# The head of a decoder block on eight cores: sums of squares on TensorE, weight pieces in one request, x's later phases held back

**Trace summary.** How to read it: one execution, slowest core, us unless ns; L and a number is a source line. 1 busy time by engine, 2 the same in 40 slices (tenths; PEclk the granted TensorE clock), 3 DMA queues, 4 the chain that set the end, 5 groups by cost and what they waited for, 6 DMA issues and landing times.

```text
span 1872.6 us, 26106 instructions; the slowest of 8 cores (1865.4 to 1872.6 us)
## 1 busy us (share of the span) xinstructions
PE 1821.0 (97%) x9526; PEld 939.3 (50%) x9526; DVE 645.7 (34%) x1000; ACT 354.0 (19%) x598; POOL 532.2 (28%) x562
## 2 busy tenths in 40 slices
PE   4999999999999999999999999999999999999996
PEld 3888556544444444444444444444444444444665
DVE  6522355422222221234213321322232132224677
ACT  5323002111111113320000000000000000026555
POOL 1577512111211124441221122012112211247332
PEclk9999999999999999999999999999999999999998
DMA  9644545433344339776345433634543454331413
GB/s 245 119 82 71 94 70 97 91 72 68 68 85 92 72 70 194 153 119 119 56 89 90 66 72 68 102 57 72 98 68 72 76 90 68 68 68 19 84 68 113
DMA packets 60364, 165.80 MB, mean 89 GB/s; under 512 B 8912, under 2 KB 23376, under 8 KB 60240
## 3 DMA queue, kind: packets, MB, share of 16 engines
q0 software_dynamic: 36720, 133.71, 41.9%
q1 hardware_dynamic: 23520, 30.42, 5.3%
HBM read 285.14 MB, written 8.39 MB: 157 GB/s over the span
## 4 chain that ended last, share of the span: by engine, by line
PE 88%; SPq 7%; DMA 2%; DVE 2%; issue 1%; ACT 0%; DVEq 0%; POOLq 0%; ACTq 0%
PE bank L394 58%; PE bank L598 16%; PE bank L579 6%; PE bank L647 5%; SPq L1354 5%; PE bank L427 2%; SPq L1348 2%; DMA big<-wflat 1%; DMA big<-x_ph 1%; DVE big L1295 1%; DMA big<-big 0%; DVE big L1300 0%; ACT big L1048 0%; DVE big L1314 0%; SPq L1338 0%
## 5 line engine op out<-in xcount | busy, mean ns | idle before, releaser
L394 PE MATMUL bank<-big 128*128 128x512 bf16 (+6 forms) x6308 | 1249.4, 358 | 18.5 <-DMA big<-wflat 9.3
L394 PEld LDWEIGHTS bank<-big 128*128 128x128 bf16 (+1 forms) x6308 | 622.2, 99 | 623.0 <-issue 26.5
L598 PE MATMUL bank<-big 128*128 128x512 bf16 x1408 | 318.3, 379 | 1.3 <-DVE big L1254 1.3
L703 POOL DMA_DIRECT2D big<-wflat x253 | 139.0, 555 | 360.5 <-PE bank L394 306.5
L819 POOL TENSOR_TENSOR big<-big 128x512 f32<-128x512 f32 x88 | 111.2, 1263 | 446.8 <-ACT big L1002 446.8
L598 PEld LDWEIGHTS bank<-big 128*128 128x128 bf16 x1408 | 137.7, 98 | 167.6 <-issue 1.7
L1002 ACT ACTIVATE big<-big 128x512 f32<-128x512 f32 x88 | 55.4, 629 | 785.7 <-DVE big L1267 785.7
L1279 DVE TENSOR_TENSOR big<-big,bank 128x512 f32<-128x512 f32 x192 | 132.0, 688 | 168.7 <-PE bank L394 168.6
L1270 DVE TENSOR_TENSOR big<-bank,big 128x512 bf16<-128x512 f32 x88 | 60.9, 692 | 243.1 <-PE bank L394 232.6
L1267 DVE TENSOR_TENSOR big<-bank,big 128x512 f32<-128x512 f32 x88 | 60.9, 692 | 233.3 <-PE bank L598 233.1
L647 PE MATMUL bank<-big 128*128 128x384 bf16 (+1 forms) x768 | 119.0, 308 | 1.2 <-DVE big L1279 1.2
(11 more groups left out here) (106 smaller groups left out, 786.9 us busy)
## 6 DMA issues: line engine op xcount, KB each, us to landing
big<-wflat POOLq DMA_DIRECT2D x254, 512.0 KB, 7.0
big<-x_ph SPq DMA_DIRECT2D x16, 528.0 KB, 20.7
big<-x_res SPq DMA_DIRECT2D x16, 512.0 KB, 4.3
out<-big SPq DMA_DIRECT2D x8, 768.0 KB, 3.5
big<-big SPq DMA_DIRECT2D x128, 16.5 KB, 3.9
big<-big SPq DMA_DIRECT2D x128, 16.0 KB, 3.1
out<-big SPq DMA_DIRECT2D x4, 512.0 KB, 3.6
big<-taps SPq DMA_DIRECT2D x1, 576.0 KB, 34.8
```

Source lines behind the costliest of these rows:

```text
L394: r = e.matmul(out, lhsT=l, rhs=rh, start=(i == 0), stop=(i == n - 1))
L598: r = e.matmul(bank[tt][:, :], lhsT=w[:, kc, :], rhs=hg(kc)[:, half[tt]], start=(kc == 0), stop=(kc == 15))
L703: e.dma_start(out=slots[SLOT_OF[i]], in_=w_d[:, i * SLOT:(i + 1) * SLOT]).then_inc(d_w[SLOT_OF[i]], 16)
```

**Timings so far.**

- time, median of 3 runs: 1869.53 us (1869.15 to 1869.6)
- the profiled execution: time: 1874.2 us
- its span on the slowest core (core 6): 1872.6 us (other cores from 1865.4)
- busy over the span: TensorE, VectorE, ScalarE, GpSimd: 97%, 34%, 19%, 28%
- TensorE busy in 0:10, 10:20, 20:30, 30:40, 40:50, 50:60 us: 0.00, 4.93, 7.58, 7.58, 4.07, 10.00 us
- granted clock in the same stretches: 1.00, 1.00, 1.00, 1.00, 0.55, 0.94
- DMA engines' busy share in them: 0.78, 0.99, 1.00, 1.00, 0.91, 0.88
- VectorE busy in 30:40, 40:50, 50:60, 60:70 us: 9.20, 4.04, 7.44, 7.28 us
- 16 bf16 matmuls of 264 columns in a row (chain, 52.27 us): 1.80 us
- VectorE L1092 (gate), L1098 and L1103 (GLU), each: 0.43, 0.44, 0.49 us
- TensorE's wait for the copies of a GLU tile (L394, up to 110 us): 1.5 us, once

**Task.**

```python
def rmsnorm(x, g):
    y = x * lax.rsqrt(jnp.mean(x * x, axis=-1, keepdims=True) + EPS)
    return y * g

# D_MODEL 2048, SEQ 8192, CONF_WIDTH 1024, CONF_K 31
n = rmsnorm(h, g_mix)
proj = jnp.einsum("bsd,dc->bsc", n, w_in)
a_h, a_b, a_c, glu_v, glu_g, gate_a, gate_b = jnp.split(proj, cuts, axis=-1)
...
bv, bg = jnp.split(b_glu, 2)
u = (glu_v + bv) * jax.nn.sigmoid(glu_g + bg)
v = causal_depthwise_conv(u, conf_dw_w) + conf_dw_b
v = jax.nn.silu(layernorm(v, conf_ln_g, conf_ln_b))
y_b = jnp.einsum("bsc,cd->bsd", v, w_pw_b) + b_pw_b
...   # mixer A, merge, SwiGLU, per-layer input embedding, final RMSNorm
```

**Change tried.**

- `xsum` of phases 0 and 1 is replaced: the squares of each quarter go to a buffer of their own, and `xsum4` sums each quarter over its four chunks with four matmuls of ones, which accumulate in PSUM; they stand between the matmuls of `gg(0, 0)` and `gg(0, 1)`. VectorE has no `xadd` in these phases.
- GpSimd asks for pieces 1, 2 and 3 in one go when the second quarter of phase 0 is there; the fifth when the first quarter of phase 3 is there; five more when its third is there.
- SyncE asks for the first and second quarter of phase 2 only when pieces 2 and 3 have landed, and for all that follows behind them; the tap table waits for piece 6.
- The order of units: tiles 0 and 1 in all four phases, then tile 2 in all four; before, tile 2 stood ahead of phase 3 of tiles 0 and 1. The orders on ScalarE and VectorE follow.

```diff
@@ -253,6 +253,7 @@
     up = reg(O_S + 8448, 8448, BF16).rearrange("p (j g t) -> p j g t", j=4, g=4)
     xacc = [reg(O_S + 8448 + 4224 * i, 4224).rearrange("p (k t) -> p k t", k=4) for i in range(2)]
     xsq = [reg(O_S + 16896 + 4224 * i, 4224).rearrange("p (k t) -> p k t", k=4) for i in range(2)]
+    xsr = xacc + xsq
     scr = reg(O_P + 1000, 64)
     dg = [reg(o, 2304, BF16).rearrange("p (d c) -> p d c", d=ND)
           for o in [O_YA + 2304 * i for i in range(7)] + [O_S + 16896 + 2304 * i for i in range(3)]]
@@ -309,6 +310,7 @@
     d_vt = [sem(f"d_vt{i}") for i in range(4)]
     d_out = sem("d_out")
     s_idn, s_cst, s_mask = sem("s_idn"), sem("s_cst"), sem("s_mask")
+    x_sp = sem("x_sp")
     x_g, x_sq, x_add, x_ss, x_std, x_inv, x_r2 = (sem("x_g"), sem("x_sq"), sem("x_add"), sem("x_ss"), sem("x_std"), sem("x_inv"),
                                                   sem("x_r2"))
     gg_full, gg_dve, gg_act, gv_full, gv_t, gv_dve, u_msk = (sem("gg_full"), sem("gg_dve"), sem("gg_act"), sem("gv_full"),
@@ -341,8 +343,8 @@
         return slots[SLOT_OF[PIDX[nm]]].rearrange("p (k c) -> p k c", k=k)
 
 
-    order = [(0, 0), (0, 1), (1, 0), (1, 1), (0, 2), (1, 2), (2, 0), (2, 1), (2, 2), (0, 3), (1, 3), (2, 3)]
-    order += [(j, h) for j in range(3, NJ) for h in range(NP)]
+    order = [(0, 0), (0, 1), (1, 0), (1, 1), (0, 2), (1, 2), (0, 3), (1, 3)]
+    order += [(j, h) for j in range(2, NJ) for h in range(NP)]
 
     def nb(j, h):
         return order.index((j, h))
@@ -416,14 +418,18 @@
 
         def gg(j, h):
             n = nb(j, h)
-            if h == 0:
+            if j and h == 0:
                 e.wait_ge(*loaded(("gg", j)))
             if n >= 3:
                 e.wait_ge(gg_dve, n - 2)
             w = wt(("gg", j), 16)
             for kc in range(16):
+                if j == 0 and h < 2 and kc % 4 == 0:
+                    xsum4(h, kc // 4)
                 if j == 0:
                     e.wait_ge(x_g, 16 * h + kc + 1)
+                if j == 0 and h == 0 and kc == 0:
+                    e.wait_ge(*loaded(("gg", 0)))
                 r = e.matmul(bank[n % 3][:, 0:TP], lhsT=w[:, kc, :], rhs=xg[:, kc, h, :], start=(kc == 0), stop=(kc == 15))
             r.then_inc(gg_full, 1)
 
@@ -436,10 +442,17 @@
             w = wt(("gv", j), 16)
             mm(e, bank[3 + n % 3][:, 0:TP], [(w[:, kc, :], xg[:, kc, h, :]) for kc in range(16)]).then_inc(gv_full, 1)
 
+        def xsum4(h, q):
+
+            e.wait_ge(x_sq, 4 * h + q + 1)
+            for k in range(4):
+                r = e.matmul(bank[6 + h][:, 0:TP], lhsT=ones, rhs=xsr[q][:, k, :], start=(q == 0 and k == 0), stop=(q == 3 and k == 3))
+            r.then_inc(x_sp, 1)
+
         def xsum(h):
-            e.wait_ge(x_add, 3 * h + 3)
-            if h >= 2:
-                e.wait_ge(x_std, h - 1)
+
+            e.wait_ge(x_add, 3 * (h - 2) + 3)
+            e.wait_ge(x_std, h - 1)
             mm(e, bank[6 + h % 2][:, 0:TP], [(ones, xacc[h % 2][:, k, :]) for k in range(4)]).then_inc(x_ss, 1)
 
         def conv_b(j):
@@ -456,36 +469,34 @@
                     r.then_inc(cv_full, 1)
 
 
-        for h in range(2):
-            gg(0, h)
-            xsum(h)
-            gv(0, h)
+        gg(0, 0)
+        gg(0, 1)
+        gv(0, 0)
+        gv(0, 1)
         gg(1, 0)
         gg(1, 1)
         gv(1, 0)
         gv(1, 1)
         gg(0, 2)
-        xsum(2)
         gv(0, 2)
         gg(1, 2)
+        xsum(2)
         gv(1, 2)
-        for h in range(3):
-            gg(2, h)
+        gg(0, 3)
+        gv(0, 3)
         xsum(3)
-        for h in range(3):
-            gv(2, h)
-        for j in range(3):
-            gg(j, 3)
-            gv(j, 3)
+        gg(1, 3)
+        gv(1, 3)
         e.wait_ge(x_std, 4)
-        for j in range(3, NJ):
+        for j in range(2, NJ):
             for h in range(NP):
                 gg(j, h)
             for h in range(NP):
                 gv(j, h)
             if j == 3:
                 conv_b(0)
-            conv_b(j - 2)
+            if j >= 3:
+                conv_b(j - 2)
         conv_b(6)
 
         def sums():
@@ -713,19 +724,15 @@
                     return
                 load()
 
-        e.wait_ge(d_x[0][2], 16)
+
+        e.wait_ge(d_x[0][1], 16)
+        for i in range(3):
+            load()
+        e.wait_ge(d_x[3][0], 16)
         load()
-        for h in (1, 2):
-            e.wait_ge(d_x[h][2], 16)
+        e.wait_ge(d_x[3][2], 16)
+        for i in range(5):
             load()
-            e.wait_ge(d_w[2 * h], 16)
-            load()
-        e.wait_ge(d_x[3][2], 16)
-        load()
-        load()
-        e.wait_ge(d_x[3][3], 16)
-        load()
-        load()
 
         mk3 = mask.unsqueeze(1).to_broadcast([128, ND * NP, 32])
 
@@ -739,7 +746,7 @@
         e.wait_ge(s_idn, 1)
         e.wait_ge(d_tab, 16)
         e.wait_ge(x_g, 64)
-        e.wait_ge(x_ss, 4)
+        e.wait_ge(x_ss, 2)
         for i in range(4):
             diag(i)
         loads_after(("gv", 0))
@@ -858,12 +865,15 @@
 
         def xsquare(h, q):
             e.wait_ge(d_x[h][q], 16)
-            if q == 0:
-                if h >= 2:
-                    e.wait_ge(x_ss, h - 1)
+            if h < 2:
+                if h:
+                    e.wait_ge(x_sp, q + 1)
+                out = xsr[q]
+            elif q == 0:
+                e.wait_ge(x_sp, 8)
                 out = xacc[h % 2]
             else:
-                n = 3 * h + q - 1
+                n = 3 * (h - 2) + q - 1
                 if n >= 2:
                     e.wait_ge(x_add, n - 1)
                 out = xsq[n % 2]
@@ -879,7 +889,10 @@
             e.activation(out=u[:, j % 4, :, 0:HP], in_=u[:, j % 4, :, 0:HP], func=AF.Copy, scale=prm[:, P_HM:P_HM + 1]).then_inc(u_msk, 1)
 
         def xstd(h):
-            e.wait_ge(x_ss, h + 1)
+            if h < 2:
+                e.wait_ge(x_sp, 4 * h + 4)
+            else:
+                e.wait_ge(x_ss, h - 1)
             e.activation(out=rq[:, h, :], in_=bank[6 + h % 2][:, 0:TP], func=AF.Sqrt, bias=epsr, scale=1.0 / D).then_inc(x_std, 1)
 
         def sig_b(j, h):
@@ -906,47 +919,44 @@
         for q in range(3):
             xsquare(1, q)
         xstd(0)
+        xsquare(1, 3)
+        xstd(1)
         table(1, AF.Sigmoid)
-        xsquare(1, 3)
         sig_b(0, 0)
-        table(2, AF.Sqrt)
-        xsquare(2, 0)
-        xsquare(2, 1)
-        xstd(1)
-        table(3, AF.Sigmoid)
         sig_b(0, 1)
         sig_b(1, 0)
+        xsquare(2, 0)
         sig_b(1, 1)
-        xsquare(2, 2)
-        xsquare(2, 3)
+        for q in range(1, 4):
+            xsquare(2, q)
+        table(2, AF.Sqrt)
+        for q in range(2):
+            xsquare(3, q)
+        xstd(2)
+        table(3, AF.Sigmoid)
+        xsquare(3, 2)
+        sig_b(0, 2)
+        xsquare(3, 3)
+        sig_b(1, 2)
         table(4, AF.Sqrt)
-        xsquare(3, 0)
-        xsquare(3, 1)
-        xstd(2)
+        xstd(3)
         table(5, AF.Sigmoid)
-        sig_b(0, 2)
-        sig_b(1, 2)
-        xsquare(3, 2)
-        xsquare(3, 3)
-        sig_b(2, 0)
-        sig_b(2, 1)
-        table(6, AF.Sqrt)
-        xstd(3)
-        table(7, AF.Sigmoid)
-        sig_b(2, 2)
-        for j in range(3):
-            sig_b(j, 3)
-            umask(j)
+        sig_b(0, 3)
+        sig_b(1, 3)
         e.wait_ge(x_inv, 4)
         e.activation(out=rq2, in_=rq, func=AF.Square).then_inc(x_r2, 1)
         e.wait_ge(x_g, 64)
-        for j in range(3, NJ):
+        for j in range(2, NJ):
             for h in range(NP):
                 sig_b(j, h)
+                if j == 2 and h == 1:
+                    umask(0)
+                    umask(1)
             umask(j)
             if j == 3:
                 evict_b(0)
-            evict_b(j - 2)
+            if j >= 3:
+                evict_b(j - 2)
         evict_b(6)
 
         def zsilu(j):
@@ -1103,48 +1113,46 @@
             e.scalar_tensor_tensor(out=u[:, j % 4, h, :], in0=pv, scalar=prm[:, P_BV + j:P_BV + j + 1], in1=sg[n % 4],
                                    op0=ALU.add, op1=ALU.mult).then_inc(gv_dve, 1)
 
-        def xpart(h, q):
-            xgain(h, q)
-            if q:
-                xadd(h, q)
-
         for q in range(4):
-            xpart(0, q)
+            xgain(0, q)
         for q in range(3):
-            xpart(1, q)
+            xgain(1, q)
         xinv(0)
         gate_b(0, 0)
-        xpart(1, 3)
-        glu(0, 0)
-        xpart(2, 0)
-        xpart(2, 1)
+        xgain(1, 3)
         xinv(1)
         gate_b(0, 1)
+        glu(0, 0)
         glu(0, 1)
         gate_b(1, 0)
+        xgain(2, 0)
         gate_b(1, 1)
-        xpart(2, 2)
-        xpart(2, 3)
+        xgain(2, 1)
+        xadd(2, 1)
         glu(1, 0)
+        xgain(2, 2)
+        xadd(2, 2)
         glu(1, 1)
-        xpart(3, 0)
-        xpart(3, 1)
+        xgain(2, 3)
+        xadd(2, 3)
+        xgain(3, 0)
+        xgain(3, 1)
+        xadd(3, 1)
         xinv(2)
```

(24 more changed lines are left out.)

**Predicted.** The head was taken as bound first by transfers, then by VectorE. 3.8 us from the 16th unit at 67 instead of 70.8 plus a 1.5 us wait gave 5.3 us, so 1864.2 us, range 1858.5 to 1868.5.

**Effect.** About level: a run takes 0.40% more time than it did.

The change made the kernel slower: 1878.62 us against 1869.9 us, medians of six runs each, ratio 1.0040 with a 95% interval of 1.0028 to 1.0051. One of the six runs after took 1926.02 us, with the cores of one die at a lower clock (0.96 to 0.97); the ratio leaves such runs out, here and in all that follows, and without it the median is 1877.72 us. The forecast was 1864.2 us. The profiled execution took 1875.89 us; its span on the slowest core (core 5) is 1874.4 us, and the median core has 1872.25 us where it had 1866.85.

What follows compares the result with a forecast made beforehand.

Steps and rivals of the forecast that it cites:

- sum for the head: First 16 units of TensorE done at about 67 us instead of 70.8: 3.8 us, plus 1.5 us for a wait.
- VectorE's stretch: Head, second reciprocal to last gain of phase 3: 26 us of work, some 28 with a wait, ending about 59.5.
- the landing of phase 1: Transfers of x in the head: phase 1 a little later than before, its last quarter at about 27.5 us.
- The row that the forecast had: Head, before the change: a weight piece asked for at 35.21 us and used at 45.93, 10.7 us.
- The way to no gain that the forecast named: Three queued pieces take DMA share, phase 1 and VectorE's chain 5 us later: 1869.2 us or slower; same 0.29, slower 0.08.
- The 24 further fp32 matmul groups: TensorE's first phases: 32 groups instead of 8, 14.2 us instead of 3.6, within idle time ahead of 31 us.
- The wait of 7.35 us for a piece: Head, before the change: TensorE idled 7.35 us for a weight piece, then ran 32 matmuls at the lower clock.
- The wait of 1.5 us ahead of the second convolution tile: TensorE's wait for that tile's copies should go, since they start 7 us of matmuls earlier: 1.5 us.

**Why the prediction was wrong.**

The forecast was 1864.2 us, 5 us faster, out of a sum for the head (the first 80 us): x's phase 1 complete at 27.5 us, then VectorE's work from the second reciprocal to the last gain of phase 3, taken as a fixed amount, then TensorE's rest up to its 16th unit (a unit is 16 matmuls) at 67 us. The kernel became slower by 0.40% (0.28 to 0.51), some 7.5 us, and the 16th unit came at 77.9 us. Two steps failed. The sum took VectorE's stretch for 26 us of work and 2 of waiting whatever its order, and TensorE's matmuls behind it for full speed; in fact the new orders made each of the two engines wait for the other, VectorE for 6.0 us, and TensorE lost 9.1 us in two units and 2.1 at the lower clock behind them. And it sized the landing of phase 1 5.4 us too early. The first makes the loss.

**The main cause is the order of work on VectorE against that on TensorE.** With VectorE's order alone changed, and phase 1 as late as in the changed kernel, the whole loss went: the time was level with the kernel before (medians 1870.74 and 1870.56 us), and 18 units were done at 74.2 us in the median of the cores instead of 79.8 (before: 74.3). In the changed kernel TensorE stands still inside the first units of phases 2 and 3, because VectorE has the gains of the third and fourth quarters of each phase (parts of the input of these units) behind additions, GLUs and, for phase 3, behind the third reciprocal. That reciprocal needs the third sum, which TensorE makes only after three of the four units of phase 2 (before: after the first). x itself was there: phase 2's last quarter was squared at 49.17 us and its gain made from 53.33 on; the third quarter of phase 3 had landed by 49.0 us, and its gain was made from 63.36 on. VectorE waited for TensorE, then TensorE for VectorE. TensorE's waits for gains in the changed kernel, up to 150 us on core 5, 6.0 us in four waits:

```profile
PE bank L433 <- DVE big L1081: 6.0, 4, 2.5
```

The order in phase 2 is the change's own doing: before, VectorE made the gains of its third and fourth quarters ahead of both GLUs.

With the pauses between single quarters the two units took 5.95 and 6.71 us where 1.80 is enough (9.1 us), and the lower clock behind the last wait (24 matmuls in 5.70 us instead of 3.58; the granted clock is 0.80 over 60 to 70 us, part of it at the lower level of 1.2 GHz) cost 2.1 us more. Moving the gains, and phase 3's additions, ahead on VectorE, and nothing else, took the ratio from 1.0040 (1.0028 to 1.0051) to 0.9985 (0.9949 to 1.0021). The waits for phase 3's gains keep their length, 0.87 and 2.5 us, with all requests as before, with pieces asked for one by one, and without the hold.

**The transfers: the step that failed first in the sum.** The forecast took the last quarter of phase 1 for 27.5 us, a little later than before, without working out what three pieces asked for at once take. With them it came at 32.9. The row that the forecast had, 10.7 us for a piece from request to use, does not show the case of three: it holds a start of some 4 us in which almost nothing of the piece moves, and then a stretch in which the weights have two thirds of the engines' time. Three pieces in one go have one such start and then only stretches of the second kind. Transfers by queue on core 5, 14 to 30 us, first before, then after (q0 the weights, q1 x; packets, MB, share of the 16 engines' time):

```profile
q1 hardware_dynamic: 1074, 4.04, 77.7%
q0 software_dynamic: 146, 0.53, 19.8%
```

```profile
q0 software_dynamic: 373, 1.39, 54.1%
q1 hardware_dynamic: 666, 2.49, 47.5%
```

In 16 us x got 2.49 MB instead of 4.04. The way to no gain that the forecast named, phase 1 5 us late, is what the transfers did; it was given too small a chance (0.29 for the same time, 0.08 for slower), and its price, 1869.2 us, was not the whole. Asking for the pieces one by one gave 4.3 us of the 7.5 back. But this lateness alone does not make the kernel slower than before: with it, TensorE had eight units done at 48.95 us, and at 52.27 before. And with all requests as before (phase 1 early) the kernel still was 0.49% slower. It eats gain; the order makes the loss. The parts do not add up: the gains moved ahead return the whole loss, the pieces asked for one by one more than half of it, both together by the time no more than the first (0.9992).

**VectorE's work, priced about right, placed wrong.** The forecast put 26 us of work and 2 of waiting between the second reciprocal and the last gain, from 31 to 59.5 us. In the trace they lie at 37.63 and 68.1: 30.5 us, 2 more, of which VectorE was busy for 24.5 and idle for 6.0. The late start was 6.6 us: 5.4 are the late quarter, and the rest lies between the quarter and the reciprocal, where the last sum took 2.78 us (1.94 for most of the earlier ones). From the last gain to the 16th unit it took 9.8 us instead of 7.5, by the lower clock. 6.6 + 2.0 + 2.3 = 10.9 us is the distance between 67 and 77.9 us. Measured from the forecast, then, the late start is the largest term; but it would have left a kernel ahead of the one before. With VectorE's order changed 6.7 of the 10.9 us went, though phase 1 stayed late. The error of method is that a sum of work was used where two engines take turns: it counted VectorE's 26 us as fixed, so that no order could be better or worse, and did not ask whether what TensorE needs next stands at the front. With the gains moved ahead VectorE has the same work, and the 16th unit was done at 71.3 us.

**The new place of tile 2** was taken as harmless. Before, tile 2's units stood between the last units of phase 2 and the first of phase 3, and TensorE had work while VectorE made phase 3's gains, with the same third reciprocal ahead of the last two of them. With tile 2 put back there the kernel was 0.23% slower than before instead of 0.40%. It is part of the same cause.

**What held.** The 24 further fp32 matmul groups cost little: TensorE did them while waiting for x (it waited 15.7 us for squares on core 5, 10.3 of them ahead of its first matmul); only the last four, 2.78 us, lie on the chain, behind the last quarter. No run took these sums out alone, but with them in place and VectorE's order changed the kernel was level with the one before. The wait of 7.35 us for a piece went. The wait of 1.5 us ahead of the second convolution tile, for which the forecast counted 1.5 us of gain, is gone from the first 150 us; but the waits for such copies differ by core and execution, from nothing to 5.4 us over the whole span in the kernel before and from nothing to 2.7 in the changed one. Nothing else behind the head changed: from the 18th unit to the end core 2 took between 1790.7 and 1792.8 us in all eight kernels.

**What to carry to other kernels.**

When work is reordered on one engine, write down for each pair of engines what the other needs next, and put that first. Two waits that kept their length to 0.01 us over four kernels with different transfers were waits for an order, and to change that order removed them. Filling an idle stretch is worth little if the reordering takes the filler from the next one: before, tile 2 was that filler. And the share of a queue read beside one outstanding transfer says little of three: look at a stretch in which both queues move.

**What the runs showed of the hardware.**

While both queues had enough to move, they moved packets in about equal numbers, and the packets of the weights took twice as long. Core 5 of the changed kernel, 22 to 26 us (packets, MB, share of the 16 engines' time):

```profile
q0 software_dynamic: 115, 0.41, 65.2%
q1 hardware_dynamic: 114, 0.43, 33.4%
```

By 16 engines and 4 us that is 0.36 us for a packet of the weights (cast on the way from fp32 to bf16, so that twice the bytes are read as are written; that this is the reason was not tested) and 0.19 us for one of x. This fits what the Trainium skill says in "DMA: Bandwidth & Descriptors", section "Queues, rings and completion order": each engine takes turns between the queues it has work for, packet by packet. So the queue with the costly packets had about two thirds of the engines here, and more when the other ran short: in 26 to 30 us on core 2, 151 packets and 79% beside 93 packets of x with the hold, 125 packets and 66% beside 124 without it. Without the hold all 16 quarters were outstanding, and phase 1 came no sooner (32.4 us).

What left x its 78% before was the start of each piece: on core 5, of the pieces asked for at 15.28 and 25.59 us, almost nothing moved ahead of 19 and 30 us. With the change the start stands there once. On core 5 the three pieces asked for at 13.44 us moved 0.02 MB by 18 us:

```profile
q1 hardware_dynamic: 346, 1.30, 97.1%
q0 software_dynamic: 5, 0.02, 3.6%
```

The same page, section "Latency and other measured facts", gives about 1 us to the first byte for transfers issued by GpSimd; on this core next to nothing moved for about 4 us, and on core 0 0.15 MB did in the same stretch (request at 12.34 us), so the start differs by core and was longer than that here, where x kept the engines full. When they were free it was shorter: with the pieces asked for one by one, the second piece on core 2, asked for at 23.60 us, moved its first 0.04 MB by 25 us, which agrees with the page better. Asked for one by one, the pieces leave phase 1 only the first of them as a rival: on core 6 its last packets moved in 25 to 26 us, and the second piece, asked for at 24.96 us, moved nothing ahead of 27 us. The price is idle engines: neither queue moved anything there in 26 to 27 and in 31 to 33 us.
